# A causal depthwise convolution of 31 taps, split over three engines instead of two

## The chip, the cores and the metric

The kernel runs on one core of a Trainium2 chip. Its time is the device time of one execution in microseconds (us). The engines of the core are called here by the names of the profile: PE (TensorE, the matrix engine), DVE (VectorE), ACT (ScalarE), POOL (GpSimd) and SP (SyncE, which here only issues transfers). Each takes its own instructions in order, and they meet only in semaphores.

## The reference

One step of a small decoder: 512 prompt tokens and 8 sample tokens, 1024 channels, two layers. Each layer is a feed-forward block, a mixer and a second feed-forward block, with a residual add after each. The mixer of the first layer is a convolution module, the mixer of the second is attention. The change lies in the convolution module:

```python
def conv_module(x_n, prev, w_in, b_in, dw, dw_b, ln_g, ln_b, w_out, b_out):
    a, g = jnp.split(x_n @ w_in + b_in, 2, axis=-1)
    u = a * jax.nn.sigmoid(g)
    full = jnp.concatenate([prev.astype(u.dtype), u], axis=1)
    c = lax.conv_general_dilated(
        full, dw[:, None, :].astype(u.dtype), window_strides=(1,), padding='VALID',
        dimension_numbers=('NWC', 'WIO', 'NWC'), feature_group_count=D_MODEL)
    c = layer_norm(c + dw_b, ln_g, ln_b)
    out = jax.nn.silu(c) @ w_out + b_out
    return out, full[:, -(CONV_WIDTH - 1):]
```

The convolution is depthwise and 31 wide: each output of a channel is the sum of 31 products of a weight of that channel and the gated value `u` of the same channel at one of the 31 last tokens.

## The kernel before

Channels lie on the 128 partitions, in `KD` = 8 tiles, and the 520 tokens along the free dimension. Every large product takes its weights in chunks of 128 output columns. For each chunk SP loads `raw` (four buffers), ACT rounds it to `w_hi` (L793, `round_hi`), DVE takes the rest `w_lo = raw - w_hi` (L1029, `split_lo`), and PE makes three products from high and low parts (L497): 8 tiles x 3 products x 2 halves of 260 tokens. `w_hi` and `w_lo` have two buffers. ACT and DVE prepare weights two chunks ahead by a call of `ahead` between their other work.

The phase `conv_in` has two chunks for each tile m of channels: the chunk of the gate g, and the chunk of the value a. The code of each engine is written out by hand, one body for each m:

- DVE scales the gate (L1053 into `t_gate`, called by `gate`), ACT takes the sigmoid of it (L861). DVE scales the value (L1053 into `t_out`) and multiplies (L1157) into `glu`, which has two buffers, and 30 columns of zeros ahead of the tokens. L1157 raises `glu_done` and so opens the taps of tile m.
- The 31 taps are shared out by `DVE_TAPS, PE_TAPS` = 20, 11, and for the last tile by `LAST_TAPS` = 18, 13. DVE makes its taps in two chains, `conv` and `conv_b`: the first of each is a product (L1125, L1127), each later one a SCALAR_TENSOR_TENSOR that multiplies a shifted piece of `glu` by its weight and adds the chain (L1130, 512 tokens). After `MID_DVE` = 10 taps it calls `gate` for the next tile, with its `w_lo`. PE makes its taps as matmuls of `glu` with diagonal matrices of weights (L519), which ACT writes (L868). In PE's order the taps of tile m come after both chunks of tile m+1, and after them the mean of tile m-2 (L506).
- At the end of the body DVE handles the 8 sample tokens (`swin`, L1167, L1173, L1175), adds its two chains (L1171) and calls `finish` for the tile before (L1138), which adds PE's sum out of `ps_all` and raises `conv_done`.

After the eight bodies come the layer norm over all channels (means on PE, then a subtraction, squares, their mean, a power and a scaling) and the product with `c_out`, which can start only when the norm is done. POOL has no work in the eight bodies: its next instruction waits for the variance of the layer norm.

Of the kernel before, what the change touches and what calls it, by code (L numbers as in the profile page):

```python
# [66 lines left out]

DVE_TAPS, PE_TAPS = 20, 11  # L70
LAST_TAPS = (18, 13)


class Phase:
# [47 lines left out]
def trunk(nc, xT, vec_d, cst_d, rope_d, lam_d, stateT, state, cache_k, cache_v, pages, w_in, w_out, c_in, c_out,  # L122
# [8 lines left out]
    with ExitStack() as ctx:  # L131
# [4 lines left out]
        def sem(name):  # L136
            return ctx.enter_context(nc.semaphore(name))
# [55 lines left out]
        def over(base, size, items):  # L193
            made, at = [], base
            for name, shape in items:
                made.append(place(name, shape, at=at))
                at = where[name][1]
            assert at <= base + size, (items, at - base - size)
            return made

        lam_row, lam_prod = over(HH, room, [("lam_row", [1, 4, HD]), ("lam_prod", [1, 2, HD])])
        conv, window = over(HL, room, [("conv", [P, KD, T]), ("window", [P, KD, CW, NS])])
        glu, conv_b, swin, tail, diag = over(HH, room, [
            ("glu", [P, 2, CW - 1 + T]), ("conv_b", [P, SEQ]), ("swin", [P, CW, NS]),
            ("tail", [P, KD, CW - 1 + NS]), ("diag", [P, 2, PE_TAPS, P])])
        k_new, = over(HL, room, [("k_new", [P, KD, T])])
        cs_k, v_tok = over(HH, room, [("cs_k", [P, 2, T]), ("v_tok", [P, KD, SEQ])])
# [63 lines left out]
        kv_out = sem("kv_out")  # L271
        out_done = sem("out_done")
        glu_done = sem("glu_done")
        win_filled = sem("win_filled")
        tapped = sem("tapped")
        diag_made = sem("diag_made")
        pe_tapped = sem("pe_tapped")
        conv_done = sem("conv_done")
        centred = sem("centred")
        ln_scaled = sem("ln_scaled")  # L280
# [56 lines left out]
        def wait_then_address(engine, semaphore, value):  # L337

            engine.wait_ge(semaphore, value)
            if not isinstance(value, int):
                engine.wait_ge(inputs, N_IN)
# [24 lines left out]

        SUMS_BEFORE = {("down", 0): KD, ("conv_out", 0): 2 * KD, ("down", 1): 3 * KD, ("down", 2): 4 * KD,
                       ("o", 0): 5 * KD, ("down", 3): 6 * KD}  # L370
        MID_DVE = 10
        Q0 = KIND["q"][0].unit0
        K0 = KIND["k"][0].unit0
        V0 = KIND["v"][0].unit0
# [6 lines left out]

        def shares(m):

            return LAST_TAPS if isinstance(m, int) and m == KD - 1 else (DVE_TAPS, PE_TAPS)

        def diagonal(m, i):

            return diag[:, (m + i // PE_TAPS) % 2 if isinstance(m, int) else m, i % PE_TAPS, :]
# [80 lines left out]
        def _(pe):  # L469
# [39 lines left out]

            def tap_products(m):  # L510

                v, n = shares(m)
                pe.wait_ge(glu_done, m + 1)
                if m >= 2:
                    pe.wait_ge(conv_done, m - 1)
                for i in range(n):
                    if i % PE_TAPS == 0:
                        pe.wait_ge(diag_made, PE_TAPS * m + min(i + PE_TAPS, n))
                    mm = nc.tensor.matmul(ps_all[:, 4 + m % 2, :], diagonal(m, i), glu[:, m % 2, v + i:v + i + SEQ],  # L519
                                          start=i == 0, stop=i == n - 1)  # L520
                mm.then_inc(pe_tapped, 1)

# [262 lines left out]
        def _(act):  # L785
# [72 lines left out]
            def conv_in(ph):  # L858
# [4 lines left out]

                def diagonals(m, slot, first, count):

                    v, _ = shares(m)
                    for i in range(first, first + count):
                        nc.scalar.activation(diagonal(slot, i), cst[:, C_ID:C_ID + P], ACT.Copy,  # L868
                                             scale=col("dw", KD * (v + i) + m)).then_inc(diag_made, 1)

                def body(g):

                    for q in range(2):
                        m = 2 * g + q
                        following = None if isinstance(m, int) and m == KD - 1 else (g + q, 1 - q)
                        act.wait_ge(glu_done, m + 1)
                        nc.scalar.activation(at(tail, m), glu[:, q, SEQ:CW - 1 + T], ACT.Copy)
                        win = window[:, m] if isinstance(m, int) else window[:, bass.ds(m, 1)].rearrange("p a j b -> p (a j) b")
                        nc.scalar.activation(win[:, CW - 1, :], glu[:, q, CW - 1 + SEQ:CW - 1 + T], ACT.Copy
                                             ).then_inc(win_filled, 1)  # L880
                        if following:
                            ahead(ph, following[0], 2 * following[1])
                            sigmoid(*following)
                            ahead(ph, following[0], 2 * following[1] + 1)
                            if not (isinstance(m, int) and m == 0):
                                wait_then_address(act, pe_tapped, m)
                            diagonals(m + 1, 1 - q, 0, PE_TAPS)
                        else:
                            act.wait_ge(pe_tapped, m)
                            diagonals(m, q, PE_TAPS, shares(m)[1] - PE_TAPS)  # L890
                ahead(ph, 0, 0)
                sigmoid(0, 0)
                ahead(ph, 0, 1)
# [119 lines left out]
        def _(dve):  # L1013
# [120 lines left out]
            def finish(m, q):  # L1134

                a = conv[:, m, 0:SEQ] if isinstance(m, int) else conv[:, bass.ds(m, 1), 0:SEQ].rearrange("p a t -> p (a t)")
                dve.wait_ge(pe_tapped, m + 1)
                nc.vector.tensor_tensor(a, a, ps_all[:, 4 + q, :], ALU.add).then_inc(conv_done, 1)  # L1138

            def conv_in(ph):  # L1140
                nc.vector.memset(glu[:, :, 0:CW - 1], 0.0).then_inc(glu_pad, 1)
# [7 lines left out]
                def body(g):  # L1149
                    for q in range(2):  # L1150
# [9 lines left out]
                        dve.wait_ge(glu_done, m + 1)  # L1160
                        a, b = taps(m, q, lambda: following and gate(*following))

                        win = window[:, m] if isinstance(m, int) else window[:, bass.ds(m, 1)].rearrange("p a j b -> p (a j) b")
                        dve.wait_ge(win_filled, m + 1)
                        w = vec[:, VEC["dw"] + m:VEC["dw"] + m + KD * (CW - 1) + 1:KD] if isinstance(m, int) else \
                            vec[:, bass.ds(VEC["dw"] + m, CW, KD)]
                        nc.vector.tensor_tensor(swin[:, :, :], win, w.unsqueeze(2).broadcast_to([P, CW, NS]), ALU.mult  # L1167
                                                ).then_inc(win_done, 1)
                        dve.wait_ge(tapped, DVE_TAPS * m + shares(m)[0])
                        dve.wait_ge(win_done, 2 * m + 1)  # L1170
                        nc.vector.tensor_tensor(a, a, b, ALU.add)  # L1171
                        cs = conv[:, m, SEQ:T] if isinstance(m, int) else conv[:, bass.ds(m, 1), SEQ:T].rearrange("p a t -> p (a t)")
                        nc.vector.tensor_reduce(cs, swin[:, :, :].rearrange("p j b -> p b j"), AX.X, ALU.add).then_inc(win_done, 1)  # L1173
                        dve.wait_ge(win_done, 2 * m + 2)
                        nc.vector.tensor_scalar(cs, cs, col("dw_b", m), None, ALU.add)  # L1175
                        if not (isinstance(m, int) and m == 0):
                            finish(m - 1, 1 - q)
# [180 lines left out]
        def _(pool):  # L1358
# [184 lines left out]
```

## Time and profile before

| | |
|---|---|
| time, median of 3 runs | 2232.12 us (2231.74 to 2235.43) |
| the profiled execution's own time | 2235.43 us |
| its span, first to last instruction | 2233.4 us |
| PE busy | 2140.6 us, 96% |
| DVE busy | 943.0 us, 42% |
| ACT busy | 619.4 us, 28% |
| POOL busy | 501.6 us, 22% |
| mean granted clock of PE | 0.97 of 2.4 GHz |

The span is what the rows below are counted in. The eight bodies of `conv_in` take the stretch from 417.2 us (the first `glu`) to 581.7 us; the layer norm lies behind it, to 611.4 us.

### The profile page before, as it was taken

How to read it: one execution, taken by the hardware profiler on the slowest of the kernel's cores; microseconds unless marked ns; L12 is line 12 of the kernel's file. 1: busy time of each engine (PE TensorE's matmuls, PEld its weight loads, DVE VectorE, ACT ScalarE, POOL GpSimd, SP SyncE). 2: the span in 40 equal slices, each digit the busy share in tenths (PEclk: the TensorE clock that was granted, in tenths of full speed). 3: DMA queues.
4: the chain of work that ended last, by engine and by line, in shares of the span. 5: the costliest groups of instructions: out<-in, count | busy, mean ns of one | idle time of the engine just before them, and what ended most of it. 6: DMA issues, size and time to landing. Idle time of an engine off the chain costs nothing.

```text
span 2233.4 us, 40029 instructions
## 1 busy us (share of the span) xinstructions
PE 2140.6 (96%) x16556; PEld 2034.3 (91%) x16556; DVE 943.0 (42%) x1149; ACT 619.4 (28%) x929; POOL 501.6 (22%) x309
## 2 busy tenths in 40 slices
PE   7999999999899999999999999999867999999997
PEld 7999999877599999999999999999645599999997
DVE  4333333698743333333343333333598243333222
ACT  4222222332432222222132222222334132222221
POOL 1323301000033332102203333112342023332211
PEclk9999999999999999999999999999867899999998
DMA  5233332211023333322343233333441323323331
GB/s 167 87 92 94 103 91 81 83 52 53 12 86 95 89 90 101 104 87 81 114 110 94 88 91 104 95 91 116 142 142 67 113 76 94 92 86 97 104 91 38
DMA packets 347164, 206.26 MB, mean 92 GB/s; under 512 B 6115, under 2 KB 338276, under 8 KB 346940
## 3 DMA queue, kind: packets, MB, share of 16 engines
q1 hardware_dynamic: 339044, 191.31, 28.7%
q10 hardware_dynamic: 6856, 7.53, 1.0%
q0 software_dynamic: 1184, 6.28, 0.8%
q8 instruction: 60, 0.98, 0.2%
q14 instruction: 20, 0.16, 0.0%
HBM read 198.52 MB, written 7.53 MB: 92 GB/s over the span
## 4 chain that ended last, share of the span: by engine, by line
PE 91%; DVE 6%; ACT 1%; issue 1%; POOL 1%; DMA 0%; POOLq 0%; DVEq 0%; ACTq 0%; SPq 0%
PE ps_all L497 82%; PE ps_all L519 3%; DVE pr L1253 2%; PE ps_all L673 1%; DVE mx L1244 1%; DVE s_dec L1319 1%; PE ps_all L506 1%; PE ps_all L560 1%; PE ps_all L570 1%; PE ps_all L594 1%; PE ps_all L635 1%; DVE at_n L1256 0%; POOL inv L1454 0%; PE ps_all L618 0%; DVE w_lo L1029 0%
## 5 line engine op out<-in xcount | busy, mean ns | idle before, releaser
L497 PE MATMUL ps_all<-xg_hi,w_hi 128*128 128x260 f32 x3456 | 704.6, 285 | 14.2 <-DVE xg_lo L1039 11.3
L793 ACT ACTIVATE w_hi<-raw 128x1024 fp32r<-128x1024 f32 (+1 forms) x296 | 334.7, 1131 | 1369.6 <-PE ps_all L497 1368.3
L497 PE MATMUL ps_all<-xg_hi,w_lo 128*128 128x260 f32 x3456 | 699.1, 284 | 0.0
L497 PE MATMUL ps_all<-xg_lo,w_hi 128*128 128x260 f32 x3456 | 698.1, 284 | 0.0
L497 PEld LDWEIGHTS ps_all<-xg_hi,w_hi 128*128 128x128 f32 x3456 | 536.9, 190 | 16.6 <-DVE w_lo L1029 13.0
L497 PEld LDWEIGHTS ps_all<-xg_hi,w_lo 128*128 128x128 f32 x3456 | 535.5, 189 | 0.0
L497 PEld LDWEIGHTS ps_all<-xg_lo,w_hi 128*128 128x128 f32 x3456 | 534.7, 189 | 0.0
L1029 DVE TENSOR_TENSOR w_lo<-raw,w_hi 128x1024 fp32r<-128x1024 f32 (+1 forms) x296 | 399.1, 1348 | 269.8 <-ACT w_hi L793 269.8
L497 PE MATMUL ps_all<-h_hi,w_hi 128*128 128x260 f32 x1664 | 341.1, 285 | 5.7 <-DVE h_lo L1193 5.7
L497 PE MATMUL ps_all<-h_hi,w_lo 128*128 128x260 f32 x1664 | 338.6, 283 | 0.0
L497 PE MATMUL ps_all<-h_lo,w_hi 128*128 128x260 f32 x1664 | 338.1, 283 | 0.0
L497 PEld LDWEIGHTS ps_all<-h_hi,w_hi 128*128 128x128 f32 x1664 | 258.7, 189 | 7.1 <-issue 4.1
L497 PEld LDWEIGHTS ps_all<-h_lo,w_hi 128*128 128x128 f32 x1664 | 259.7, 189 | 0.0
L497 PEld LDWEIGHTS ps_all<-h_hi,w_lo 128*128 128x128 f32 x1664 | 258.9, 189 | 0.0
L1384 POOL TENSOR_TENSOR t_gate<-t_act,rstd 128x520 f32<-128x520 f32 x88 | 162.4, 1846 | 359.5 <-ACT t_act L829 359.5
L1053 DVE TENSOR_TENSOR t_gate<-ps_all,rstd 128x520 f32<-128x520 f32 x120 | 84.0, 700 | 371.7 <-PE ps_all L497 368.7
L1386 POOL TENSOR_TENSOR h_lo<-t_out,h_hi 128x520 f32 x88 | 151.7, 1723 | 348.7 <-ACT h_hi L837 348.7
L1091 DVE TENSOR_TENSOR t_out<-ps_all,t_gate 128x520 f32<-128x520 f32 x88 | 61.6, 700 | 300.5 <-PE ps_all L497 298.0
L1369 POOL TENSOR_TENSOR acc<-acc,sq 128x520 f32<-128x520 f32 x42 | 74.9, 1783 | 450.4 <-ACT sq L855 450.4
L1108 DVE SCALAR_TENSOR_TENSOR x<-ps_all,x 128x520 f32 (+1 forms) x40 | 28.0, 699 | 192.3 <-PE ps_all L497 192.3
L1454 POOL TENSOR_TENSOR inv<-var,minus_half 128x6 f32<-128x6 f32 (+2 forms) x17 | 19.3, 1138 | 301.6 <-DVE var L1046 220.6
L519 PE MATMUL ps_all<-glu,diag 128*128 128x512 f32 x180 | 78.6, 592 | 0.0
(158 smaller groups left out, 1226.9 us busy)
## 6 DMA issues: line engine op xcount, KB each, us to landing
raw<-w_in SPq DMA_DIRECT2D x176, 512.0 KB, 3.7
raw<-w_out SPq DMA_DIRECT2D x64, 704.0 KB, 4.2
raw<-c_in SPq DMA_DIRECT2D x16, 512.0 KB, 3.8
raw<-w_kv SPq DMA_DIRECT2D x16, 512.0 KB, 3.7
page<-cache_k SPq DMA_DIRECT2D x16, 512.0 KB, 4.5
page<-cache_v SPq DMA_DIRECT2D x14, 512.0 KB, 4.7
raw<-c_out SPq DMA_DIRECT2D x8, 512.0 KB, 3.7
raw<-w_q SPq DMA_DIRECT2D x8, 512.0 KB, 3.6
```

The source lines that it names most:

```text
L497: mm = nc.tensor.matmul(unit[slot][:, s, :], w[:, c % 2, k * P:(k + 1) * P], m[:, s * HALF:(s + 1) * HALF], start=kk == 0 and i == 0, stop ...
L506: mm = nc.tensor.matmul(out[:, s, :], ones_d[:, :], src[:, s * HALF:(s + 1) * HALF], start=m == 0, stop=m == KD - 1)
L519: mm = nc.tensor.matmul(ps_all[:, 4 + m % 2, :], diagonal(m, i), glu[:, m % 2, v + i:v + i + SEQ], start=i == 0, stop=i == n - 1)
L793: nc.scalar.activation(w_hi[:, c % 2, 0:w], raw[:, c, 0:w], ACT.Copy).then_inc(hi_made, 1)
L1029: nc.vector.tensor_tensor(w_lo[:, c % 2, 0:w], raw[:, c, 0:w], w_hi[:, c % 2, 0:w], ALU.subtract).then_inc(weights_ready, 1)
L1053: return nc.vector.tensor_tensor(halves(out), unit[slot], halves(rstd[:, :]), ALU.mult)
L1091: nc.vector.tensor_tensor(halves(t_out[:, q, :]), unit[1], halves(t_gate[:, q, :]), ALU.mult).then_inc(drained, 1)
L1108: nc.vector.scalar_tensor_tensor(xm, unit[slot], by, xm, op, ALU.add).then_inc(drained, 1)
L1253: link(nc.vector.tensor_scalar(pr[:, e, 1, 0:keys], pr[:, e, 1, 0:keys], rl2[:, e:e + 1], None, ALU.mult))
L1369: i = nc.gpsimd.tensor_tensor(acc[:, :], acc[:, :], src, ALU.add)
L1384: nc.gpsimd.tensor_tensor(t_gate[:, q, :], t_act[:, q, :], rstd[:, :], ALU.mult).then_inc(act_scaled, 1)
L1386: nc.gpsimd.tensor_tensor(at(h_lo, 2 * g + q), t_out[:, q, :], at(h_hi, 2 * g + q), ALU.subtract).then_inc(h_ready, 1)
```

## The change

The taps are shared out over three engines. `DVE_TAPS` goes from 20 to 14, `PE_TAPS` from 11 to 5, and 12 new `POOL_TAPS` come in; the last tile has 12, 9 and 10. For a tap of POOL's share, ACT makes the product of the shifted piece of `glu` with the weight into `tap` (three buffers), and POOL adds the products up in `conv_p` (two buffers): 12 products on ACT and 11 adds on POOL for a tile. `finish` on DVE gets a second add, of `conv_p`. The copies of the tail of `glu` go from ACT to DVE. On ACT the rounding of weights, the sigmoid and the diagonals, which stood in a row, now stand between the products, at the fourth and seventh of them, and each product from the fourth on waits for an earlier add of POOL, since the buffers of `tap` go round.

```diff
-DVE_TAPS, PE_TAPS = 20, 11
-LAST_TAPS = (18, 13)
+DVE_TAPS, POOL_TAPS, PE_TAPS = 14, 12, 5
+LAST_TAPS = (12, 9, 10)
...
-        MID_DVE = 10
+        MID_HI, MID_GATE, MID_DVE = 4, 7, 7
...
                 def body(g):

                     for q in range(2):
                         m = 2 * g + q
                         following = None if isinstance(m, int) and m == KD - 1 else (g + q, 1 - q)
+                        v, count, n = shares(m)
                         act.wait_ge(glu_done, m + 1)
-                        nc.scalar.activation(at(tail, m), glu[:, q, SEQ:CW - 1 + T], ACT.Copy)
-                        win = window[:, m] if isinstance(m, int) else window[:, bass.ds(m, 1)].rearrange("p a j b -> p (a j) b")
-                        nc.scalar.activation(win[:, CW - 1, :], glu[:, q, CW - 1 + SEQ:CW - 1 + T], ACT.Copy
-                                             ).then_inc(win_filled, 1)
-                        if following:
-                            ahead(ph, following[0], 2 * following[1])
-                            sigmoid(*following)
-                            ahead(ph, following[0], 2 * following[1] + 1)
-                            if not (isinstance(m, int) and m == 0):
-                                wait_then_address(act, pe_tapped, m)
-                            diagonals(m + 1, 1 - q, 0, PE_TAPS)
-                        else:
-                            act.wait_ge(pe_tapped, m)
-                            diagonals(m, q, PE_TAPS, shares(m)[1] - PE_TAPS)
+                        for i in range(count):
+                            if following and i == MID_HI:
+                                ahead(ph, following[0], 2 * following[1])
+                            if following and i == MID_GATE:
+                                sigmoid(*following)
+                                ahead(ph, following[0], 2 * following[1] + 1)
+                                if not (isinstance(m, int) and m == 0):
+                                    wait_then_address(act, pe_tapped, m)
+                                diagonals(m + 1, 1 - q, 0, PE_TAPS)
+                            if n > PE_TAPS and i == 3:
+                                act.wait_ge(pe_tapped, m)
+                                diagonals(m, q, PE_TAPS, n - PE_TAPS)
+                            j = v + i
+                            if i >= 3:
+                                wait_then_address(act, tap_added, (POOL_TAPS - 1) * m + max(i - 3, 1))
+                            elif not (isinstance(m, int) and m == 0):
+                                last = POOL_TAPS - 1 - (POOL_TAPS - 1 - i) % 3
+                                wait_then_address(act, tap_added, (POOL_TAPS - 1) * (m - 1) + last)
+                            nc.scalar.activation(tap[:, i % 3, :], glu[:, q, j:j + SEQ], ACT.Copy,
+                                                 scale=col("dw", KD * j + m)).then_inc(tap_made, 1)
...
                 dve.wait_ge(pe_tapped, m + 1)
-                nc.vector.tensor_tensor(a, a, ps_all[:, 4 + q, :], ALU.add).then_inc(conv_done, 1)
+                nc.vector.tensor_tensor(a, a, ps_all[:, 4 + q, :], ALU.add).then_inc(joined, 1)
+                dve.wait_ge(joined, m + 1)
+                dve.wait_ge(tap_added, (POOL_TAPS - 1) * m + shares(m)[1] - 1)
+                nc.vector.tensor_tensor(a, a, conv_p[:, q, :], ALU.add).then_inc(conv_done, 1)
...
+                        nc.vector.tensor_copy(at(tail, m), glu[:, q, SEQ:CW - 1 + T])
                         win = window[:, m] if isinstance(m, int) else window[:, bass.ds(m, 1)].rearrange("p a j b -> p (a j) b")
-                        dve.wait_ge(win_filled, m + 1)
+                        nc.vector.tensor_copy(win[:, CW - 1, :], glu[:, q, CW - 1 + SEQ:CW - 1 + T]).then_inc(win_done, 2)
+                        dve.wait_ge(win_done, 4 * m + 2)
...
             def conv_in(ph):
+                for m in range(KD):
+                    if m >= 2:
+                        pool.wait_ge(conv_done, m - 1)
+                    for i in range(1, shares(m)[1]):
+                        pool.wait_ge(tap_made, POOL_TAPS * m + i + 1)
+                        if i == 1:
+                            s = nc.gpsimd.tensor_tensor(conv_p[:, m % 2, :], tap[:, 0, :], tap[:, 1, :], ALU.add)
+                        else:
+                            pool.wait_ge(tap_added, (POOL_TAPS - 1) * m + i - 1)
+                            s = nc.gpsimd.tensor_tensor(conv_p[:, m % 2, :], conv_p[:, m % 2, :], tap[:, i % 3, :], ALU.add)
+                        s.then_inc(tap_added, 1)
                 squares[0] += KD
                 rms()
```

## Rows read from the trace of the kernel before

**Rows 1.** The chain that ended last, 515 to 612 us: start us, us, what.
```profile
523.94 11.54 PE ps_all L497 x96
535.48 9.44 PE ps_all L519 x22
544.92 0.88 PE ps_all L506 x4
...
581.69 0.71 DVE conv L1186
```

**Rows 2.** Busy time of each engine in stretches of the span.
```profile
417.90:564.40 146.50, 146.50 (x825) 110.31 (x825) 135.96 (x210) 47.05 (x122) 0.00 (x0) 1.00 0.18 51
...
581.70:611.40 29.70, 20.04 (x98) 16.42 (x98) 17.07 (x27) 17.51 (x25) 1.32 (x1) 0.83 0.02 6
```

**Rows 3.** Timeline of DVE, parts of one body: start us, us, what.
```profile
520.79 1.22 DVE L1029 TENSOR_TENSOR w_lo<-raw,w_hi 128x1024 fp32r<-128x1024 f32 x1
521.92 0.54 DVE L1125 TENSOR_SCALAR conv<-glu,vec 128x512 f32 x1
...
522.78 0.74 DVE L1130 SCALAR_TENSOR_TENSOR conv<-glu,vec,conv 128x512 f32 x1
523.44 0.74 DVE L1130 SCALAR_TENSOR_TENSOR conv_b<-glu,vec,conv_b 128x512 f32<-128x512 f32 x1
...
538.61 0.41 DVE L1167 TENSOR_TENSOR swin<-window,vec 128x248 f32 x1
539.05 0.69 DVE L1171 TENSOR_TENSOR conv<-conv,conv_b 128x512 f32 x1
...
540.43 0.68 DVE L1138 TENSOR_TENSOR conv<-conv,ps_all 128x512 f32 x1
541.03 0.69 DVE L1053 TENSOR_TENSOR t_out<-ps_all,rstd 128x520 f32<-128x520 f32 x1
541.76 0.76 DVE L1157 SCALAR_TENSOR_TENSOR glu<-t_out,vec,t_act 128x520 f32<-128x520 f32 x1
```

**Rows 4.** Timeline of DVE, the `glu` of the first and of the last body.
```profile
417.21 0.76 DVE L1157 SCALAR_TENSOR_TENSOR glu<-t_out,vec,t_act 128x520 f32<-128x520 f32 x1
...
563.74 0.76 DVE L1157 SCALAR_TENSOR_TENSOR glu<-t_out,vec,t_act 128x520 f32<-128x520 f32 x1
```

**Rows 5.** Timelines of DVE and POOL at 387 us, in the first `down` phase.
```profile
387.49 1.63 DVE L1029 TENSOR_TENSOR w_lo<-raw,w_hi 128x1408 fp32r<-128x1408 f32 x1 [0.78 <-ACT w_hi L793]
388.68 1.60 POOL L1369 TENSOR_TENSOR acc<-acc,sq 128x520 f32<-128x520 f32 x1 [14.30 <-ACT sq L855]
389.03 1.80 DVE L1039 SCALAR_TENSOR_TENSOR xg_lo<-x,vec,xg_hi 128x520 fp32r<-128x520 f32 x1
```

**Rows 6.** Single lines (the first from 280 to 412 us): durations in ns, min/median/max.
```profile
L1039 DVE SCALAR_TENSOR_TENSOR xg_lo<-x,vec,xg_hi x8: 755/1804/1809, 293.9 to 404.1; - x6, 128x520 fp32r<-128x520 f32 x2
...
L1415 POOL TENSOR_TENSOR k_new<-t_act,t_out x8: 1277/1301/1322, 1054.8 to 1097.7; 128x520 f32<-128x520 f32 x8
...
L1053 DVE TENSOR_TENSOR t_gate<-ps_all,rstd x120: 693/700/700, 28.7 to 2081.6; 128x520 f32<-128x520 f32 x120
```

**Rows 7.** Timelines of POOL and DVE in the attention, 1610 to 1620 us.
```profile
1610.38 2.69 POOL L1441 TENSOR_TENSOR kprod<-page,qb 128x1024 f32<-128x1024 f32 x1 [13.73 <-DMA qb<-q_dram]
...
1612.57 0.53 DVE L1245 TENSOR_SCALAR nmx<-mx 128x2 f32<-128x2 f32 x1
...
1616.85 2.34 POOL L1441 TENSOR_TENSOR kprod<-page,qb 128x1024 f32<-128x1024 f32 x1 [3.78 <-DVE s_dec L1319]
...
1617.01 2.33 DVE L1253 TENSOR_SCALAR pr<-pr,rl 128x256 f32<-128x256 f32 x1
```

**Rows 8.** Timelines of ACT, in the first `down` phase and in one body.
```profile
387.36 0.71 ACT L852 ACTIVATE xg_hi<-x,vec 128x520 fp32r<-128x520 f32 x1
387.98 0.62 ACT L855 ACTIVATE sq<-x 128x520 f32<-128x520 f32 x1
...
535.51 1.06 ACT L793 ACTIVATE w_hi<-raw 128x1024 fp32r<-128x1024 f32 x1 [4.09 <-PE ps_all L497]
536.48 3.31 ACT L868 ACTIVATE diag<-cst,vec 128x128 f32<-128x128 f32 x11
```

More of the change, by code:

```diff
@@ L201, in trunk @@
         lam_row, lam_prod = over(HH, room, [("lam_row", [1, 4, HD]), ("lam_prod", [1, 2, HD])])
-        conv, window = over(HL, room, [("conv", [P, KD, T]), ("window", [P, KD, CW, NS])])
-        glu, conv_b, swin, tail, diag = over(HH, room, [
-            ("glu", [P, 2, CW - 1 + T]), ("conv_b", [P, SEQ]), ("swin", [P, CW, NS]),
+        conv, window, conv_p = over(HL, room, [("conv", [P, KD, T]), ("window", [P, KD, CW, NS]), ("conv_p", [P, 2, SEQ])])
+        glu, tap, conv_b, swin, tail, diag = over(HH, room, [
+            ("glu", [P, 2, CW - 1 + T]), ("tap", [P, 3, SEQ]), ("conv_b", [P, SEQ]), ("swin", [P, CW, NS]),
             ("tail", [P, KD, CW - 1 + NS]), ("diag", [P, 2, PE_TAPS, P])])
@@ L273, in trunk @@
         glu_done = sem("glu_done")
-        win_filled = sem("win_filled")
+        tap_made = sem("tap_made")
+        tap_added = sem("tap_added")
         tapped = sem("tapped")
@@ L277, in trunk @@
         pe_tapped = sem("pe_tapped")
+        joined = sem("joined")
         conv_done = sem("conv_done")
@@ L382, in shares @@
         def shares(m):
-            return LAST_TAPS if isinstance(m, int) and m == KD - 1 else (DVE_TAPS, PE_TAPS)
+            return LAST_TAPS if isinstance(m, int) and m == KD - 1 else (DVE_TAPS, POOL_TAPS, PE_TAPS)
         def diagonal(m, i):
@@ L510, in tap_products @@
             def tap_products(m):
-                v, n = shares(m)
+                v, p, n = shares(m)
                 pe.wait_ge(glu_done, m + 1)
@@ L518, in tap_products @@
                         pe.wait_ge(diag_made, PE_TAPS * m + min(i + PE_TAPS, n))
-                    mm = nc.tensor.matmul(ps_all[:, 4 + m % 2, :], diagonal(m, i), glu[:, m % 2, v + i:v + i + SEQ],
+                    mm = nc.tensor.matmul(ps_all[:, 4 + m % 2, :], diagonal(m, i), glu[:, m % 2, v + p + i:v + p + i + SEQ],
                                           start=i == 0, stop=i == n - 1)
@@ L864, in diagonals @@
                 def diagonals(m, slot, first, count):
-                    v, _ = shares(m)
+                    v, p, _ = shares(m)
                     for i in range(first, first + count):
                         nc.scalar.activation(diagonal(slot, i), cst[:, C_ID:C_ID + P], ACT.Copy,
-                                             scale=col("dw", KD * (v + i) + m)).then_inc(diag_made, 1)
+                                             scale=col("dw", KD * (v + p + i) + m)).then_inc(diag_made, 1)
                 def body(g):
@@ L1169, in body @@
                         dve.wait_ge(tapped, DVE_TAPS * m + shares(m)[0])
-                        dve.wait_ge(win_done, 2 * m + 1)
+                        dve.wait_ge(win_done, 4 * m + 3)
                         nc.vector.tensor_tensor(a, a, b, ALU.add)
@@ L1173, in body @@
                         nc.vector.tensor_reduce(cs, swin[:, :, :].rearrange("p j b -> p b j"), AX.X, ALU.add).then_inc(win_done, 1)
-                        dve.wait_ge(win_done, 2 * m + 2)
+                        dve.wait_ge(win_done, 4 * m + 4)
                         nc.vector.tensor_scalar(cs, cs, col("dw_b", m), None, ALU.add)
```

## The prediction

> **What bounds the kernel now.** I read the chain that ended last first, because DVE's, ACT's and POOL's work in the eight bodies is worth something only where PE waits for it. In the chain [rows 1] nothing but PE stands between 515 and 581.69 us: two chunks in 11.54 us, eleven taps in 9.44 us (22 passes, so 0.858 us a tap), one mean in 0.88 us, 21.86 us a body. The busy times agree: from 417.9 to 564.4 us, seven bodies, PE is busy for all of 146.5 us and at full granted clock, DVE for 136.0, ACT for 47.1, POOL for nothing [rows 2]. So the seven bodies take 20.9 us on the mean, and a tap taken from PE is worth 0.86 us for as long as nobody else becomes slower than PE. DVE is close behind, with 93%, so the question is what the change does to DVE. For that I went through the timeline of one body on DVE [rows 3], took starts and not durations (the end of an instruction overlaps the next), and then looked for places anywhere in the trace where POOL and DVE work at once [rows 5 to 7], since the bodies of before have none.
>
> **The change on each engine, if they don't disturb each other.** PE: 11.54 + 5 x 0.858 + 0.88 = 16.7 us a body, 5.15 less. DVE per body, by starts [rows 3]: two `w_lo` at 1.13, the first product of each chain 0.86 together, twelve SCALAR_TENSOR_TENSOR at 0.66 (7.92), `t_gate` 0.62 (as `t_out` without its wait), two copies of the tail, estimated 0.25 in all, `swin` 0.44, sum of the chains with the sample's steps 1.38, PE's sum 0.60, the new add of `conv_p` 0.70 with the wait on its predecessor, `t_out` 0.73, `glu` 0.67. Sum 16.4 us. ACT: twelve products at 0.62, the pace of a pass over 520 elements [rows 8], 7.5 us; two roundings at 0.97, five diagonals at 0.30, a sigmoid of 0.7: 11.6 us. POOL: eleven adds. An add over 520 elements takes 1.28 us at its least [rows 6], so 1.26 over 512; with 0.15 from a semaphore to the start it is 15.5 us. All four lie under 20.9, and by this count alone the kernel gets faster.
>
> **What the count leaves out: DVE and POOL exclude each other.** At 387.49 us DVE runs `w_lo`, which reads two tiles of SBUF. POOL's add begins at 388.68, while it runs, and ends at 390.28: 1.28 us, its least duration, after `w_lo` let go at about 389.0. DVE's next instruction, `xg_lo`, begins at 389.03 and takes 1.80 us instead of 0.755; it ends at 390.83, 0.55 after POOL's end [rows 5]. It waited for the whole of POOL's add. This is no single case: of the eight `xg_lo` of that phase the median is 1804 ns [rows 6]. Two things follow. A DVE instruction with two inputs in SBUF and a POOL add don't overlap. And when POOL is waiting at the end of one DVE instruction, POOL goes first and the next DVE instruction waits, though it follows at once. `xg_lo` is a SCALAR_TENSOR_TENSOR with a column of weights, the very form of a tap. Instructions with one input in SBUF are not free either where they run in the fast form: a TENSOR_SCALAR over 256 elements took 2.33 us, one over 2 elements 0.53 us, and both ended just behind POOL's end [rows 7]. Free are those that read PSUM: L1053 has 700 ns as its largest of 120 [rows 6].
>
> The Trainium skill states this (SBUF — State Buffer, Who interferes with whom): a DVE instruction with two SBUF inputs, or in a two-port mode, and a GpSimd instruction that reads SBUF take a shared pair of ports as an exclusive lock, and the loser waits for the whole instruction. It also warns (Perfetto Trace Analysis, Optimizing Scalar/DVE Operations) that moving work between the two might not help. The rows agree; without the lock the count above would stand, with it the one below.
>
> **The body with the exclusion.** As long as both have work they alternate: an add of 1.26, then a tap of DVE, which lets go 0.45 after POOL's end (0.55 less the 0.10 by which its end overlaps the next). That is 1.71 us for a tap that took 0.66. POOL's next add is issued 0.15 after its last, inside these 0.45, so DVE can't slip in a second tap. From the end of `glu` at 0 us:
> - DVE makes `w_lo` and its first product until 1.6. Add 1, ready at 1.35 (two products of ACT), holds until 2.85; DVE's second product until 3.15; add 2 until 4.4; a tap until 4.85; then four rounds of 1.71 (adds 3 to 6) until 11.7.
> - The gate, 0.62, reads PSUM: 12.35. ACT stands in its seventh place since 6.9 and waits for this gate; behind the gate come sigmoid 0.7, rounding 0.97, diagonals 1.5 and product 0.62, so add 7 is ready at 16.1. Meanwhile DVE works alone: `w_lo` to 13.5, five taps to 16.8.
> - Add 7 to 18.05, tap 18.5, add 8 19.75, tap 20.2, add 9 21.45, both small copies 21.55, add 10 22.8, `swin` 23.05, add 11 24.3, sum of the chains 24.8.
> - No add is left: sample's steps 25.55, PE's sum 26.15, `conv_p` 26.85, `t_out` 27.6, `glu` 28.3.
>
> So a body takes 28.3 us, 11.9 more than DVE's own 16.4, and DVE is the bound. PE with 16.7 waits 11.6 us in each. What is queued behind DVE: `w_lo` for the second chunk of the next tile comes only after `glu`, and PE waits there.
>
> **The sum.** The first `glu` ends at 417.9 as before; the first body has no `finish` (1.3 less). The last `glu` then ends at 417.9 + 7 x 28.3 - 1.3 = 614.7; before it was at 564.4 [rows 4]. The last body has 12 taps on DVE and 9 on POOL: until add 2 4.4, six rounds of 1.71 to add 8 at 14.7, a tap 15.1, three alone 17.1, copies 17.35, `swin` 17.8, sum and sample 19.2, `finish` twice at 1.3 21.8, mean 1.0: 22.8. (PE's ten taps, 8.6 us, and the second five diagonals are over by then even at half clock.) The means end at 637.5, against 581.7 before [rows 1]: +55.8 us. To this comes the clock. In the layer norm of before PE is idle 9.7 of 29.7 us and the mean granted clock is 0.83 [rows 2], which is a third of the stretch at the lower level of 1.2 GHz. Now PE stands idle some 12 us ahead of its last mean, so I expect the lower level to come earlier and to cover part of the 8.8 us of means and squares: some 5 us of work at half speed, +2.5. Sum +58 us. The profiled span goes from 2233.4 to about 2291; the median of the runs shown lies 1.3 below the span, so I take 2232.1 + 58 = **2290 us**. Everything behind the layer norm stays as it is.
>
> **Bounds of the unknown.** The trace never shows alternation over many instructions, only pairs. Lower: the two exclude each other but lose nothing else, and POOL's adds lie wherever DVE reads PSUM or reduces. DVE's excluding work is 12 x 0.66 + 2.26 + 0.86 + 0.67 + 0.44 + 0.61 + 0.61 = 13.4, less 11 x 0.21 for the part that is covered while it waits, 11.1; with 13.9 of adds 25.0 a body: +31 us in the end. Upper: each add loses another 0.15 (its start is not covered), 30 a body, +69, and 5 for the clock: +74. I take the timeline, as it is built from the pairs of rows 5.
>
> **Rivals.**
> - *No exclusion among the taps* (chance 0.07). The bound is the slowest of the count, PE with 16.7, in practice 16.8: the last `glu` at 535.5, the last body 14.3, means end at 549.8, 32 us less: 2200 us. The point from which it decides is the wait per add: (20.9 - 16.4) / 11 = 0.4 us; below it the kernel gets faster. The rows show 1.05 (1.71 against 0.66). What speaks for it: `tap`, `glu` and `conv` in these bodies lie elsewhere than the tiles of the rows, and POOL's spans are rough. Against: three kinds of DVE instruction end 0.15 to 0.55 behind POOL's end.
> - *Mild exclusion* (0.22): POOL's work slips into DVE's free places, 25 to 27 a body, +31 to +45: 2263 to 2277.
> - *PE falls to 1.2 GHz in its gaps and becomes the bound* (0.06). At half clock all the time a body costs PE 33.4 us, and the seven end at 650 instead of 614.7, which gives some 2325 us. Against: as PE fills up it is busy again, and rows 2 show it at full clock then; it has 11.6 us to spare in each body.
> - *Nothing to be seen* (0.02): the waits happen to come to 0.4 us per add; 2232 us.
>
> **How the numbers follow.** Alternation as worked out 0.63, its own range 2275 to 2306. The range for 8 in 10 takes in most of the mild case and the upper bound: 2257 to 2306; outside lie the faster rival, the clock rival and a little on both sides. A change of 0.2% (4.5 us) is about what can be told from none. Slower by more 0.91, within it 0.02, faster 0.07.
>
> **What would show it.** L1130 (94 instances) with a median near 1.8 us (start to start 1.71) where POOL adds, and 0.75 where it doesn't; POOL's adds with 1.26 to 1.9 us; a hole of 4 to 5 us on POOL behind its sixth add, ended by ACT; DVE busy for nearly all of each body, PE idle about 10 us ahead of each odd chunk and released by DVE's `w_lo`; `glu` spaced 28 us. If the spacing is near 17 the exclusion is wrong; if it is near 25 the order of taking turns is.

## The result, and the profile after

The changed kernel takes 2285.17 us (median of 4 runs, 2284.14 to 2289.54) against 2232.7 us before; the ratio is 1.024, with a 95% interval of 1.0227 to 1.0252. It is slower by 52.5 us. The profiled execution of after has a span of 2291.0 us, which is 57.6 us more than the profiled one of before, and so 5 us more than the medians differ by. It is a long execution: the spans of the four timed ones are 2282.3 to 2287.6 us. Most of what it has too much does not lie in the changed code: the trace of the kernel `pe1` below has the same bodies (27.5 us each) and a span of 2284.6, and of the 6.4 us between the two 4.3 lie behind the first `k_new` of the attention layer (at 1111.7 and 1109.6 us), where both run the same code. What makes that part of an execution longer or shorter is not known. Places are compared within the two traces, times by the medians.

The waits of PE in the eight bodies come first (engine, line, what it waited for: us in total, times, longest). Before, PE waited for nothing there [rows 1, 2]; now it waits for DVE's `w_lo`, six times, 52.0 us, 9.5 at the longest. (A seventh wait, 13.56 us for the last `glu`, ends at 611.27, just outside the stretch of this view.)

```profile
PE ps_all L499 <- DVE w_lo L1038: 52.0, 6, 9.5
```

The stretches of the three parts, with the columns of [rows 2]: the seven bodies, the last body with the means, the layer norm. DVE is busy for 98% of the bodies, PE for 66%, at a mean granted clock of 0.82 where it was 1.00.

```profile
417.90:610.50 192.60, 127.78 (x756) 108.72 (x754) 189.56 (x188) 85.79 (x146) 115.54 (x77) 0.82 0.14 41
610.50:635.40 24.90, 15.76 (x32) 7.79 (x32) 22.06 (x25) 7.52 (x14) 12.07 (x8) 0.71 0.07 21
635.40:668.20 32.80, 23.56 (x98) 19.49 (x98) 17.08 (x27) 17.52 (x25) 1.34 (x1) 0.68 0.02 5
```

The `glu` of the first and of the last body on DVE's timeline, which answer to [rows 4]: 192.56 us for seven bodies, 27.5 on the mean.

```profile
417.90 0.76 DVE L1169 SCALAR_TENSOR_TENSOR glu<-t_out,vec,t_act 128x520 f32<-128x520 f32 x1
...
610.46 0.76 DVE L1169 SCALAR_TENSOR_TENSOR glu<-t_out,vec,t_act 128x520 f32<-128x520 f32 x1
```

One body on DVE's timeline, from `glu` on (start us, us, what). It answers to [rows 3]:

```profile
527.77 0.76 DVE L1169 SCALAR_TENSOR_TENSOR glu<-t_out,vec,t_act 128x520 f32<-128x520 f32 x1 [0.25 <-DVE t_out L1062]
...
529.58 0.54 DVE L1134 TENSOR_SCALAR conv<-glu,vec 128x512 f32 x1
530.04 0.48 DVE L1136 TENSOR_SCALAR conv_b<-glu,vec 128x512 f32<-128x512 f32 x1
530.43 1.77 DVE L1139 SCALAR_TENSOR_TENSOR conv<-glu,vec,conv 128x512 f32 x1
532.13 1.77 DVE L1139 SCALAR_TENSOR_TENSOR conv_b<-glu,vec,conv_b 128x512 f32<-128x512 f32 x1
...
537.23 1.75 DVE L1139 SCALAR_TENSOR_TENSOR conv<-glu,vec,conv 128x512 f32 x1
538.90 0.69 DVE L1062 TENSOR_TENSOR t_gate<-ps_all,rstd 128x520 f32<-128x520 f32 x1
539.51 1.68 DVE L1038 TENSOR_TENSOR w_lo<-raw,w_hi 128x1024 fp32r<-128x1024 f32 x1
541.12 0.74 DVE L1139 SCALAR_TENSOR_TENSOR conv_b<-glu,vec,conv_b 128x512 f32<-128x512 f32 x1
541.78 0.74 DVE L1139 SCALAR_TENSOR_TENSOR conv<-glu,vec,conv 128x512 f32 x1
...
543.77 1.78 DVE L1139 SCALAR_TENSOR_TENSOR conv_b<-glu,vec,conv_b 128x512 f32<-128x512 f32 x1
545.47 1.78 DVE L1139 SCALAR_TENSOR_TENSOR conv<-glu,vec,conv 128x512 f32 x1
547.18 1.77 DVE L1139 SCALAR_TENSOR_TENSOR conv_b<-glu,vec,conv_b 128x512 f32<-128x512 f32 x1
548.87 1.24 DVE L1175 COPY tail<-glu 128x38 f32 x1
...
550.32 1.43 DVE L1181 TENSOR_TENSOR swin<-window,vec 128x248 f32 x1
551.78 0.69 DVE L1185 TENSOR_TENSOR conv<-conv,conv_b 128x512 f32 x1
```

The same body on the timelines of POOL, which merge its adds, and of ACT:

```profile
530.28 1.37 POOL L1424 TENSOR_TENSOR conv_p<-tap 128x512 f32<-128x512 f32 x1 [6.55 <-ACT tap L898]
531.80 8.31 POOL L1427 TENSOR_TENSOR conv_p<-conv_p,tap 128x512 f32<-128x512 f32 x5
543.56 7.91 POOL L1427 TENSOR_TENSOR conv_p<-conv_p,tap 128x512 f32<-128x512 f32 x5 [3.45 <-ACT tap L898]
...
535.18 0.72 ACT L898 ACTIVATE tap<-glu,vec 128x512 f32<-128x512 f32 x1 [0.50 <-POOL conv_p L1427]
539.73 0.73 ACT L863 ACTIVATE t_act<-t_gate,vec 128x520 f32<-128x520 f32 x1 [3.83 <-DVE t_gate L1062]
```

From 530.43 the taps of DVE start every 1.70 us and last 1.77, as long as POOL adds; between 541.12 and 543.77, where POOL has nothing, they start every 0.66 and last 0.74. POOL's adds start every 1.70 us too: the five take 8.31 us, some 1.54 each with 0.14 between them, where one alone takes 1.26. So each add waits for the tap before it, and the tap behind it waits for the add. In this body the eleven adds hold up eleven instructions of DVE: eight of its twelve taps, `w_lo`, the copy and `swin`. The hole on POOL from 540.11 to 543.56 is ACT's: ACT is idle from 535.9 to 539.73, waiting for DVE's `t_gate`, and then makes sigmoid, weights and diagonals. A copy of 38 elements, 548.87, takes 1.24 us, and `swin` 1.43 instead of the 0.41 of [rows 3].

The taps and POOL's adds over all bodies (ns, min/median/max). Of the 94 taps 65 are held up (1.74 us or more) and 29 are not (0.75 or less), and none lies between:

```profile
L1139 DVE SCALAR_TENSOR_TENSOR conv<-glu,vec,conv x47: 739/1758/1862, 420.6 to 626.6; 128x512 f32 x24, 128x512 f32<-128x512 f32 x23
L1139 DVE SCALAR_TENSOR_TENSOR conv_b<-glu,vec,conv_b x47: 739/1770/1830, 421.2 to 627.2; 128x512 f32<-128x512 f32 x47
...
L1427 POOL TENSOR_TENSOR conv_p<-conv_p,tap x77: 1262/1539/2071, 422.6 to 624.6; 128x512 f32<-128x512 f32 x77
```

At the end PE's last two means and the means of the squares take 3.84 and 10.60 us. The granted clock, as a share of 2.4 GHz, is 0.50 throughout the first, behind 8.33 us in which PE was idle, and 0.71 on the mean over the second (the lower level, 1.2 GHz, up to about 643.0 us); before, the means of the squares took 7.79 us at 1.00:

```profile
631.52 3.84 PE L508 MATMUL ps_all<-conv,ones_d 128*128 128x260 f32 x8 [8.33 <-DVE conv L1150]
636.96 10.60 PE L508 MATMUL ps_all<-sq,ones_d 128*128 128x260 f32 x32 [1.61 <-ACT sq L911]
```

### The profile page after: what moved, and what is told of

It is laid out like the page before. It is cut to its first block, busy times and chain, and to the rows that moved or that the text cites. A ratio compares the mean times of both kernels' runs of the same rounds, so it can differ in the third digit from the quotient of the medians.

```text
span 2291.0 us, 40108 instructions
## 1 busy us (share of the span) xinstructions
PE 2122.5 (93%) x16466; PEld 2032.9 (89%) x16466; DVE 1003.8 (44%) x1125; ACT 664.0 (29%) x961; POOL 630.0 (27%) x394
## 4 chain that ended last, share of the span: by engine, by line
PE 81%; DVE 13%; issue 3%; ACT 1%; POOL 1%; DVEq 0%; DMA 0%; POOLq 0%; ACTq 0%; SPq 0%
PE ps_all L499 76%; DVE conv_b L1139 2%; DVE conv L1139 2%; DVE pr L1267 2%; PE ps_all L675 1%; DVE w_lo L1038 1%; DVE mx L1258 1%; DVE s_dec L1333 1%; PE ps_all L562 1%; PE ps_all L508 1%; DVE at_n L1270 1%; PE ps_all L572 1%; PE ps_all L637 0%; PE ps_all L596 0%; POOL inv L1479 0%
## 5 line engine op out<-in xcount | busy, mean ns | idle before, releaser
L1427 POOL TENSOR_TENSOR conv_p<-conv_p,tap 128x512 f32<-128x512 f32 x77 | 116.2, 1509 | 34.0 <-ACT tap L898 23.3
L898 ACT ACTIVATE tap<-glu,vec 128x512 f32<-128x512 f32 x93 | 62.9, 715 | 83.7 <-DVE glu L1169 60.8
```

The lines of the kernel that those rows point to most:

```text
L898: nc.scalar.activation(tap[:, i % 3, :], glu[:, q, j:j + SEQ], ACT.Copy, scale=col("dw", KD * j + m)).then_inc(tap_made, 1)
L1427: s = nc.gpsimd.tensor_tensor(conv_p[:, m % 2, :], conv_p[:, m % 2, :], tap[:, i % 3, :], ALU.add)
```

## The experiments

Ten more kernels were run beside the kernel of before. The times are medians; before was 2232.7 us beside the changed kernel, 2232.8 beside `d22` and `late`, and 2233.7 beside the other eight. The kernels `narrow`, `half`, `pe1` and `writeonly` leave out a part of the sum and serve as experiments only; the others compute the whole result.

| kernel | us | ratio to before (95%) | forecast |
|---|---|---|---|
| changed kernel | 2285.17 | 1.024 (1.0227 to 1.0252) | 2290 |
| adds over 8 columns (`narrow`) | 2201.35 | 0.9855 (0.9836 to 0.9874) | 2198 to 2210 |
| adds over 256 columns (`half`) | 2238.55 | 1.0031 (1.002 to 1.0041) | 2240 |
| one of PE's 5 taps (`pe1`) | 2287.94 | 1.025 (1.0233 to 1.0267) | 2285 |
| POOL only writes (`writeonly`) | 2202.29 | 0.9859 (0.9841 to 0.9877) | 2197 to 2206 |
| chains in PSUM, 14, 12, 5 (`psum2`) | 2239.46 | 1.0028 (1.0017 to 1.0039) | 2218 |
| chains in PSUM, 16, 6, 9 (`psum696`) | 2231.88 | 0.9991 (0.9979 to 1.0002) | 2229 |
| shares 18, 4, 9 in SBUF (`pool4`) | 2248.08 | 1.007 (1.0053 to 1.0087) | 2243 |
| before with 21, 10 (`d21`) | 2228.18 | 0.9977 (0.9968 to 0.9986) | 2229 |
| before with 22, 9 (`d22`) | 2232.81 | 1.0001 (0.9991 to 1.0011) | 2231 |
| before with late means (`late`) | 2234.33 | 1.0005 (0.9995 to 1.0015) | 2233 or 2237 to 2241 |

**The length of POOL's adds.** Two kernels keep every instruction and every wait of the change and only shorten the adds (the first add of a tile likewise; one clearing of `conv_p` ahead of the bodies comes in).

```diff
-s = nc.gpsimd.tensor_tensor(conv_p[:, m % 2, :], conv_p[:, m % 2, :], tap[:, i % 3, :], ALU.add)
+s = nc.gpsimd.tensor_tensor(conv_p[:, m % 2, 0:8], conv_p[:, m % 2, 0:8], tap[:, i % 3, 0:8], ALU.add)
```

> The changed kernel, with each of POOL's adds over 8 of the 512 columns; every instruction, wait and semaphore stays (left out: 504 of 512 columns of POOL's sum, so the output lacks them). Exclusion (POOL's adds hold DVE up for their whole length): an add then takes about 0.2 us (from 1.28 us for 520 and 2.34 us for 1024 columns), so DVE's body falls from 27.5 us to its own 16.4 to 17.5 us and the time to 2198 to 2210 us, below the kernel of before (2232.7). Rival 1, the order on ACT (weights, sigmoid and diagonals behind products) or the waits between ACT, POOL and DVE: they are all still there, so the time stays near 2285. Rival 2, PE at 1.2 GHz is the bound: a body would stay above 25 us, time above 2265.

> The changed kernel with adds over 256 of the 512 columns (left out: the other 256 of POOL's sum). Exclusion: an add takes 0.72 instead of 1.26 us, so each of 11 adds costs DVE 0.54 us less: body 27.5 - 5.9 = 21.6 us, last body 4.3 less, in all 45 us less than the changed kernel: 2240 us (2234 to 2248), half way between the changed kernel and the narrow one. Rival 1 (waits and order): near 2285. If the price were one per instruction and not per length: near 2285 too, while the narrow one would also stay.

The narrow kernel, taps of one chain and POOL's adds (ns, min/median/max), and then the same of the half kernel:

```profile
L1139 DVE SCALAR_TENSOR_TENSOR conv_b<-glu,vec,conv_b x47: 736/743/753, 422.1 to 544.0; 128x512 f32<-128x512 f32 x47
L1428 POOL TENSOR_TENSOR conv_p<-conv_p,tap x77: 201/392/1252, 422.6 to 543.6; 128x8 f32<-128x8 f32 x77
```

```profile
L1139 DVE SCALAR_TENSOR_TENSOR conv_b<-glu,vec,conv_b x47: 737/1210/1235, 420.4 to 578.9; 128x512 f32<-128x512 f32 x47
L1428 POOL TENSOR_TENSOR conv_p<-conv_p,tap x77: 721/997/1596, 421.3 to 576.8; 128x256 f32<-128x256 f32 x77
```

The median of a tap goes with the length of the add: 743 ns with 8 columns, 1210 with 256, 1770 with 512. The times go with it: 2201, 2239, 2285. Between adds of 0.72 and of 1.26 us lie 46.6 us of the kernel, and 85 adds at 0.54 are 45.9: within this range each microsecond of adding is a microsecond of the kernel. From 0.72 to the narrow adds (0.20 at the least) it is 37.2 us for 44, since DVE's body then comes down to PE's 16.7 us: in the narrow kernel PE is busy for 114.4 of the 116.6 us of its seven bodies. The order on ACT and the waits are all in the narrow kernel, which is faster than before: they cost nothing that can be seen, and the rival of the two is out. The narrow kernel also says what the change would be worth without the exclusion: 32 us, and this is the figure of the prediction's first rival.

**Is PE the bound?**

```diff
-                for i in range(n):
+                for i in range(0, n, PE_TAPS):
...
-                                          start=i == 0, stop=i == n - 1)
+                                          start=i == 0, stop=i + PE_TAPS >= n)
```

> The changed kernel with one of PE's 5 taps in each tile, two of 10 in the last (left out: the other taps' part of the sum); all else stays. Exclusion with DVE as the bound: nothing on the path shortens, 2285 us within 5. Rival 2 (PE, at half clock a part of the time, is the bound or shares it): 4 taps less are 3.4 us a body at full and 6.9 at half clock, 24 to 50 us less.

The last `glu` of this kernel is at 609.7 us (first and last start in the row), that of the changed kernel at 610.5, and PE is busy for 109 of 194 us at a mean clock of 0.79:

```profile
L1169 DVE SCALAR_TENSOR_TENSOR glu<-t_out,vec,t_act x8: 758/760/761, 417.3 to 609.7; 128x520 f32<-128x520 f32 x8
...
417.00:611.00 194.00, 108.57 (x704) 100.87 (x703) 190.93 (x190) 86.61 (x147) 115.32 (x77) 0.79 0.15 41
```

With 36 of PE's 45 taps gone the kernel is not faster: its ratio, 1.025, has an interval that overlaps that of the changed kernel, and its bodies take the same 27.5 us. So PE's taps are not on the path of the bodies, although the clock is at its lower level for a part of them.

**What of POOL's work excludes DVE?**

```diff
-s = nc.gpsimd.tensor_tensor(conv_p[:, m % 2, :], conv_p[:, m % 2, :], tap[:, i % 3, :], ALU.add)
+s = nc.gpsimd.memset(conv_p[:, m % 2, :], 0.0)
```

> The changed kernel with POOL's adds replaced by POOL filling the same 512 columns of its sum with zeros (left out: POOL's whole share of the sum): POOL writes SBUF and reads none of it. If only POOL's reads exclude a second input of DVE: taps stay at 0.75 us, the body is DVE's own, 2197 to 2206 us, as with the narrow adds. If any work of POOL on SBUF excludes it: taps are held up by the length of the fill, and the time lies in between, above 2215.

POOL's fills, DVE's taps of one chain, and the first product of that chain, a TENSOR_SCALAR in the fast form:

```profile
L1427 POOL MEMSET conv_p<- x77: 524/526/624, 422.6 to 544.0; 128x512 f32 x77
...
L1139 DVE SCALAR_TENSOR_TENSOR conv_b<-glu,vec,conv_b x47: 737/743/751, 422.2 to 544.9; 128x512 f32<-128x512 f32 x47
L1136 DVE TENSOR_SCALAR conv_b<-glu,vec x8: 478/481/829, 421.1 to 538.2; 128x512 f32<-128x512 f32 x8
```

A fill takes POOL 526 ns, there are 77 and 8 of them, and no tap is held up: 751 ns at most. The TENSOR_SCALAR, which has one input but runs in the fast form, reached 829 ns, against 481 at its median: at 538.18 us it began while a fill ran and ended behind it. So it is POOL's reading that stands against the second input of a tap. The Trainium skill says so (SBUF — State Buffer, Who interferes with whom): a DVE instruction with two SBUF inputs contends with a GpSimd instruction that reads SBUF, and not with one that only writes it. This run agrees, 743 against 1770 ns.

**Taking the second input out of SBUF.** Complete kernels, in which DVE's two chains lie in banks 6 and 7 of PSUM; the banks are freed by making all means at the end.

```diff
-                chains = (conv[:, m, 0:SEQ] if isinstance(m, int) else conv[:, bass.ds(m, 1), 0:SEQ].rearrange("p a t -> p (a t)"),
-                          conv_b[:, :])
+                tile = conv[:, m, 0:SEQ] if isinstance(m, int) else conv[:, bass.ds(m, 1), 0:SEQ].rearrange("p a t -> p (a t)")
+                chains = (ps_all[:, 6, :], ps_all[:, 7, :])
...
-                        i = nc.vector.scalar_tensor_tensor(out, src, w, out, ALU.mult, ALU.add)
+                        to = tile if j == shares(m)[0] - 2 else out
+                        i = nc.vector.scalar_tensor_tensor(to, src, w, out, ALU.mult, ALU.add)
...
-                return chains
+                return tile, chains[1]
...
-                            if m >= 3:
-                                conv_mean(m - 3)
...
-                for m in range(KD - 3, KD):
+                pe.wait_ge(conv_done, KD - 1)
+                for m in range(KD):
                     mm = conv_mean(m)
```

> The changed kernel complete, but DVE's two chains of taps are kept in two banks of PSUM (the means of all eight tiles are made at the end, which frees the banks): a tap of DVE then has one input in SBUF and one in PSUM. Exclusion: taps and POOL's adds overlap. DVE's own body is 16.8 us, and what still collides (second rounding, copies, swin) adds 1 to 3 us: body 18 to 20 us; the late means cost 4 to 5 us once. Time 2218 us (2208 to 2232), below the kernel of before. Rival 1 (order and waits): near 2290. If the price came from POOL's and DVE's traffic to SBUF in general rather than from the second input: above 2260.

DVE and POOL in one body of it, and PE's means at the end:

```profile
500.03 0.81 DVE L1133 TENSOR_SCALAR ps_all<-glu,vec 128x512 f32<-128x512 f32 x1
500.75 0.74 DVE L1135 TENSOR_SCALAR ps_all<-glu,vec 128x512 f32<-128x512 f32 x1
501.40 3.38 DVE L1139 SCALAR_TENSOR_TENSOR ps_all<-glu,vec,ps_all 128x512 f32<-128x512 f32 x5
...
505.30 2.10 DVE L1037 TENSOR_TENSOR w_lo<-raw,w_hi 128x1024 fp32r<-128x1024 f32 x1
507.33 3.38 DVE L1139 SCALAR_TENSOR_TENSOR ps_all<-glu,vec,ps_all 128x512 f32<-128x512 f32 x5
...
513.07 1.46 DVE L1181 TENSOR_TENSOR swin<-window,vec 128x248 f32 x1
...
515.85 1.30 DVE L1189 TENSOR_SCALAR conv<-conv,vec  x1
...
517.88 1.23 DVE L1150 TENSOR_TENSOR conv<-conv,conv_p 128x512 f32 x1
519.03 0.69 DVE L1061 TENSOR_TENSOR t_out<-ps_all,rstd 128x520 f32<-128x520 f32 x1
519.95 0.76 DVE L1169 SCALAR_TENSOR_TENSOR glu<-t_out,vec,t_act 128x520 f32<-128x520 f32 x1 [0.23 <-DVE t_out L1061]
...
502.16 7.81 POOL L1427 TENSOR_TENSOR conv_p<-conv_p,tap 128x512 f32<-128x512 f32 x5
511.54 7.02 POOL L1427 TENSOR_TENSOR conv_p<-conv_p,tap 128x512 f32<-128x512 f32 x5 [1.57 <-ACT tap L897]
...
577.20 10.34 PE L508 MATMUL ps_all<-conv,ones_d 128*128 128x260 f32 x32 [3.97 <-DVE conv L1150]
```

Five taps take 3.38 us under POOL's adds: none is held up, and over all bodies a tap takes 746 ns at its median and 752 at most. 45.7 us of the loss are back (2285.17 to 2239.46), which is the mechanism seen from the other side. But the forecast was 21 us too low, and the kernel is not below the one of before, as was expected, but 0.28% above it. What still reads two inputs from SBUF, or one in the fast form, is held up more than I had put down: `w_lo` 2.10 instead of 1.22, `swin` 1.46 instead of 0.41, the small TENSOR_SCALAR 1.30 instead of 0.23, `conv_p` 1.23 instead of 0.69, together some 3.5 us, and the first products into PSUM lose the fast form (0.81 and 0.74). The bodies take 20.6 us on the mean (417.3 to 561.6), not 18 to 20, and the late means take 10.34 us, not 4 to 5. For the price of the late means by themselves there is a kernel of before with that part of the edit only:

> The kernel of before with the means of all eight tiles made behind the eight bodies, as the PSUM runs have them, and nothing else changed. It gives the price of that arrangement by itself: 0.88 us less in each of seven bodies, five more means on the path at the end, some 5 us. If it costs nothing net: 2233 us (2230 to 2237), and psum2's miss lies in its bodies; if it costs the 9 us that psum2 shows between its last finish and the end of the means: 2237 to 2241.

```profile
578.43 7.28 PE L506 MATMUL ps_all<-conv,ones_d 128*128 128x260 f32 x32 [1.70 <-DVE conv L1137]
```

The kernel `late` takes 1.5 us more than before, which can't be told from nothing; its eight means take 7.28 us at a granted clock of 1.00. So of psum2's 21 us some 11 lie in the bodies (20.6 against the middle of 18 to 20, seven times). Some 3 us (10.34 less 7.28) come from the clock: PE was idle for 3.97 us ahead of the means, and the granted clock was 1.00 when PE went idle and 0.50 over the first 3.8 us of them. The rest of the 21 us is not broken down.

With six taps on POOL instead of twelve:

```diff
-DVE_TAPS, POOL_TAPS, PE_TAPS = 14, 12, 5
-LAST_TAPS = (12, 9, 10)
+DVE_TAPS, POOL_TAPS, PE_TAPS = 16, 6, 9
+LAST_TAPS = (14, 6, 11)
...
-        MID_HI, MID_GATE, MID_DVE = 4, 7, 7
+        MID_HI, MID_GATE, MID_DVE = 2, 4, 7
```

> DVE's chains in PSUM as in the run psum2, with shares 16, 6, 9 (14, 6, 11 in the last tile). Complete. PE's body is 11.54 + 9 x 0.858 = 19.3 us, DVE's own 18.2; five adds instead of eleven leave about 1 us of collisions. Body 19.5 against 20.6 in psum2 and 20.9 before, the late means cost 5 to 9 us once: 2229 us (2222 to 2237).

It takes 2231.88 us, which can't be told from before. The bodies take (557.1 - 419.2) / 7 = 19.7 us, 1.2 less than before. In the two profiled executions the first `glu` comes 2.0 us later than before and the last 6.6 earlier, the end of the means only 2.6 earlier: the late end takes back 4 us.

**Other shares.** First with few taps on POOL and the chains in SBUF:

```diff
-DVE_TAPS, POOL_TAPS, PE_TAPS = 14, 12, 5
-LAST_TAPS = (12, 9, 10)
+DVE_TAPS, POOL_TAPS, PE_TAPS = 18, 4, 9
+LAST_TAPS = (16, 4, 11)
...
-        MID_HI, MID_GATE, MID_DVE = 4, 7, 7
+        MID_HI, MID_GATE, MID_DVE = 1, 3, 9
```

> The changed kernel with other shares: 18 taps on DVE, 4 on POOL, 9 on PE (16, 4, 11 in the last tile), chains in SBUF. Complete. Exclusion: an add costs DVE 1.05 us (1.71 - 0.66), a tap that DVE makes itself 0.66, so giving a tap from DVE to POOL makes the body longer: 27.5 + 4 x 0.66 - 8 x 1.05 = 21.7 us, against 20.9 of before; with the last tile's 3.5 more than before, 2243 us (2238 to 2248): still slower than before, but far from 2285. Rival 1 (the order on ACT and its waits, which stay): above 2265. If only too many adds were the trouble and few come free: below 2232.

`pool4` came at 2248.08, just outside what was expected; its bodies take (573.1 - 417.2) / 7 = 22.3 us instead of 21.7. (Counted up from DVE's own 16.4, with four more taps at 0.66 and three adds at 1.05, it is 22.2.) Even three adds a tile cost more than they bring. Then the kernel of before, without POOL:

```diff
-DVE_TAPS, PE_TAPS = 20, 11
+DVE_TAPS, PE_TAPS = 21, 10
```

> The kernel of before with 21 taps on DVE and 10 on PE (last tile 18 and 13), no POOL. PE's body falls from 21.86 to 21.0 us, DVE's rises from some 19.8 to 20.5 and stays below it: 4 us less, 2229 us (2226 to 2232). If DVE were already sharing the bound: 2232 to 2237.

The same with 22, 9:

> The kernel of before with 22 taps on DVE and 9 on PE (last tile 18 and 13), no POOL. PE's body falls to 20.1 us, DVE's rises to 21.1 and becomes the bound: no gain over the run d21, 2231 us (2227 to 2235). If DVE's own body had more room than counted: 2224.

These two, in a stretch of the bodies (us, then busy PE, PEld, DVE, ACT, POOL, clock), `d21` and then `d22`:

```profile
460.00:558.00 98.00, 98.00 (x563) 75.02 (x562) 96.38 (x151) 30.10 (x73) 0.00 (x0) 1.00 0.19 55
```

```profile
460.00:540.00 80.00, 78.07 (x446) 59.54 (x446) 78.81 (x121) 22.81 (x56) 0.00 (x0) 1.00 0.19 54
```

With 21 taps PE is still busy throughout and DVE for 98%; with 22 DVE is at 98.5% and PE begins to wait (78.07 of 80.00). One tap moved from PE to DVE is what the balance of before had left: 2228.18 us, ratio 0.9977 (0.9968 to 0.9986), the fastest of the complete kernels here. The second tap takes it back: 2232.81 us.

## Why the prediction was right, and where its terms were off

The forecast was 2290 us, slower by 58; measured 2285.17, slower by 52.5. The mechanism was as forecast. The order of the first adds and the end of the last body were not, and several terms were off in size, in both directions. Places are starts in the trace, and the end of an instruction is where the next one starts. Point by point:

- *The bound before, and the count without exclusion.* PE was put at 21.86 us a body, and at 16.7 without the exclusion, which gives 2200 us: the narrow and the write-only kernel come at 2201 and 2202, with bodies of 16.7 ((535.4 - 418.8) / 7). The term is confirmed to 2 us.
- *Exclusion and alternation.* 1.71 us a tap was forecast from one pair [rows 5] and 1.70 is what the timeline shows. The parts hold too: the add that begins at 531.80 ends at 533.35, the tap beside it, from 532.13, at 533.90, 0.55 later, as in [rows 5]; the next add begins 0.15 after the end of the one before, for which the prediction had shown no row. No second tap slips in between two adds that follow each other directly. POOL's add reads 1.54 us at its median, within the 1.26 to 1.9 named, with a longest of 2.07, above it.
- *The body.* 28.1 us on the mean over seven were forecast (28.3, less the first one's 1.3), 27.5 measured: 0.6 too much, which is 4 us over seven. The main part lies in the place of the first adds. I had add 1 ahead of DVE's second product. In the body shown it came behind it (530.28 against 530.04), so that only five and not six instructions of DVE are held up before the gate, and `t_gate` starts 10.45 us after the end of `glu`, where I had 11.7. Half a microsecond of this comes back, as the sixth add then falls on the `w_lo` behind the gate (1.68 us instead of 1.22), and 0.3 in the steps behind the last add. The second body went as forecast (its `glu` starts at 444.02): its second product is held up, `t_gate` starts 11.58 us after the end of `glu`, and the body takes 28.2 us. The first took 26.1 (forecast 27.0), the other five 27.4 to 27.8.

```profile
446.30 1.50 DVE L1136 TENSOR_SCALAR conv_b<-glu,vec 128x512 f32<-128x512 f32 x1
```

- *The waits.* The hole on POOL behind its sixth add is there, 3.45 us long and ended by ACT, where I had 4 to 5. PE's waits for `w_lo` are 8.7 us on the mean where I had about 10.
- *The last body.* 22.8 us to the end of the means were forecast; from the end of `glu`, 611.13, to 635.37 it is 24.2. DVE's part went as forecast, the last `finish` ends at 632.8 (21.7 against 21.8). But PE made two means around it, 3.84 us from 631.52, where I had put one of 1.0. The mean of tile 6 waits for the `finish` of tile 6, which comes only 1.3 us before the last one; and the granted clock was 0.50, so that a mean took 1.9 us where it takes 1.04 at the full level (at 622.15). This term was 1.4 us too small.
- *The clock.* +2.5 us were put down for the layer norm. From the first subtraction, 635.4, to 668.2, where the last tile of the norm releases PE, it takes 32.8 us against 29.7 before: +3.1. The cause is what was named, the means of the squares take 10.60 us instead of 7.79.
- *PE's falling clock as the bound.* It did fall in the bodies, to a mean of 0.82 of the full level over the stretch, where PE waits for `w_lo`; but `pe1` shows that this costs nothing there, as PE has the time.
- *The sum.* +55.8 + 2.5 = +58.3 was forecast, against +57.6 by the spans. That the two lie so close is in part luck, as errors of both signs meet: bodies 4.2 less, first `glu` 0.7 later, last body 1.4 more, layer norm 0.6 more, and 0.8 behind it, where the forecast had nothing. The medians differ by 52.5 only. Against them the forecast was 5.5 us too high, and the 0.7 us by which it misses the trace are no measure of how good it was.

The rivals are settled by runs: no exclusion (the taps are held up, and the narrow kernel shows what it would have given), mild exclusion (27.5 lies above its 25 to 27, if only by half a microsecond, and DVE's taps wait for the whole of POOL's adds), PE as the bound (`pe1`).

## What to carry to other kernels

Before work is moved from DVE to POOL, look in the trace for a place where both run, and see whether the DVE instruction ends just behind POOL's; if it does, a POOL instruction can cost DVE nearly its whole length (here 1.05 of 1.26 us), and POOL's idle time is not free time. The price is one of form and not of load: a tap of DVE with its second input in PSUM did not pay it, nor did a tap beside a POOL instruction that only writes; an instruction of DVE in the fast form still paid beside the writes. Balance two engines that are both nearly full by single taps: here that brought 0.23%, where twelve taps made on ACT and added up on an idle POOL cost 2.4%.

## What the runs showed of the hardware that was not expected

Where both have work waiting, POOL goes first not once but every time: over a run of five adds DVE got one tap in between each two, with a period of 1.70 us. Small instructions pay nearly in full: a copy of 38 elements took 1.24 us instead of 0.17 (as in the last body, where POOL is done), and in `psum2` a TENSOR_SCALAR over 8 elements took 1.30 instead of 0.23. POOL also waits for DVE, so the exclusion works both ways: an add over 8 columns took from 201 to 1252 ns, and this one of the narrow kernel, 1.04 us long, began beside a `w_lo` and ended just behind it:

```profile
491.63 1.21 DVE L1038 TENSOR_TENSOR w_lo<-raw,w_hi 128x1024 fp32r<-128x1024 f32 x1
491.86 1.04 POOL L1428 TENSOR_TENSOR conv_p<-conv_p,tap 128x8 f32<-128x8 f32 x1 [0.35 <-ACT tap L898]
```
